# Mamba mixer of a decoder trunk: the samples' state step of a group is moved from the group's head loop to the stretch before it

### Which function is being tuned?

```python
M_GROUPS, M_HPG, M_HEAD_DIM, M_D_STATE, M_CHUNK = 4, 8, 64, 128, 128
proj = h @ w_in                                   # z, x|B|C, dt
xbc, conv_new = causal_dwconv(xbc, conv_prev, conv_w, conv_b); xbc = silu(xbc)
dt = softplus(dt_raw + dt_bias); a = -exp(a_log)
# prompt (512 tokens): chunked scan per group, y = y_diag + y_off, h_last
# samples (8 tokens, T = 1): the same recurrence in one step per head, from their own state
#   h = exp(dt * a) * h + (dt * x) B^T            (64 x 128 for each head; 8 heads a group)
#   y = h C
y = y + d_skip * x
y = y * silu(z)                                   # gate
yg = yg * rsqrt(mean(yg * yg) + EPS)              # RMSNorm over each of the 4 groups
out = (y * norm_w) @ w_out                        # h (all samples) is an output too
```

### What was edited?

The row transposes and expansions go to PSUM bank 4, after the first z projection of the group (`sample_rows`), and ScalarE's copy of the factors and VectorE's `xdt` go with them. GpSimd's own program is the same; it starts when `xdt` and the rows are there. VectorE's sums move: for g >= 1, samples 0 to 5 between the output additions, the token multiplies and the chunk states, and 6 and 7 at heads 1 and 2; for g = 0, samples 0 and 1 before the head loop and the rest at heads 1 to 6. The sync engine's queue is put in a matching order: stores and loads of states between the weight loads.

```diff
@@ -1828,29 +1828,51 @@
                         load_state(k)
                     for n in range(4):
                         ahead(n)
+                    def state_step(k):
+
+                        g, b = divmod(k, B)
+                        sp.wait_ge(S["ms_new"], k + 1)
+                        if b == 2:
+                            load_rows(g, 3)
+                        sp.dma_start(ssm(o[11][0, b], g), ms_b[:, k % NR, :, :]).then_inc(S[f"ms_st{k % NR}"], 16)
+                        if k + NR - 1 < MG * B:
+                            load_state(k + NR - 1)
+
                     for g in range(MG):
-                        for unit in table_units(g):
-                            if unit[3] == 0:
-                                ahead(slot_of(unit))
-                            if g >= 1 and unit[2:] == (0, 0):
-                                for q in range(2):
-                                    ahead(o_slot(g - 1, q))
+                        ahead(M_SLOT[("z", g, 0)])
+                        if g >= 1:
+                            ahead(o_slot(g - 1, 0))
+                        else:
+                            ahead(M_SLOT[("z", g, 1)])
                         sp.wait_ge(S["exs_cp"], g + 1)
                         sp.dma_start(brow[g].rearrange("(b n) -> b n", b=B), bsr[:, :]).then_inc(S["bs_st"], 16)
                         sp.wait_ge(S["bs_st"], 16 * (g + 1))
                         for j in range(3):
                             load_rows(g, j)
-                        for hd in range(HPG):
-                            k = g * B + hd
-                            unit = head_unit(g, hd)
-                            if unit and unit[3] == 0:
-                                ahead(slot_of(unit))
-                            sp.wait_ge(S["ms_new"], k + 1)
-                            if hd == 2:
-                                load_rows(g, 3)
-                            sp.dma_start(ssm(o[11][0, hd], g), ms_b[:, k % NR, :, :]).then_inc(S[f"ms_st{k % NR}"], 16)
-                            if k + NR - 1 < MG * B:
-                                load_state(k + NR - 1)
+                        if g >= 1:
+                            state_step(g * B)
+                            ahead(o_slot(g - 1, 1))
+                            state_step(g * B + 1)
+                            state_step(g * B + 2)
+                            if g + 1 < MG:
+                                ahead(M_SLOT[("z", g, 1)])
+                            state_step(g * B + 3)
+                            state_step(g * B + 4)
+                        else:
+                            for b in range(2):
+                                state_step(b)
+                        if g + 1 < MG:
+                            ahead(M_SLOT[("x", g + 1, 0)])
+                        for b in range(5 if g >= 1 else 2, B):
+                            if b == 5 and g == 0:
+                                ahead(M_SLOT[("x", g + 1, 1)])
+                            state_step(g * B + b)
+                        if g + 1 < MG:
+                            if g >= 1:
+                                ahead(M_SLOT[("x", g + 1, 1)])
+                            ahead(M_SLOT[("x", g + 1, 2)])
+                        else:
+                            ahead(M_SLOT[("z", g, 1)])
                         sp.wait_ge(S["ho_cp"], g + 1)
                         sp.dma_start(ssm(o[6][0, 0], g), hout[:, :, :]).then_inc(S["ho_st"], 16)
                     for q in range(2):
@@ -1997,6 +2019,19 @@
                         pe.matmul(PS[:, 6, 0:T - P], sel[:, 1, i:i + 1].to_broadcast([P, P]), rowsR[:, P:T],
                                   start=True, stop=True).then_inc(S["exp_bc"], 1)
 
+                    def sample_rows(g):
+
+                        if g >= 1:
+                            pe.wait_ge(S["dec_exp"], g * HPG)
+                        xc = xcs[:, g % 2, :, :]
+                        for j in range(2):
+                            ins = pe.transpose(PS[0:B, 4, j * MN:(j + 1) * MN], xc[:, GB + j, T:NT], ident[:, :])
+                        pe.wait_ge(S["smp_exp"], 1)
+                        for j in range(GB):
+                            ins = expand(PS[:, 4, 2 * MN + j * 2 * B:2 * MN + (j + 1) * 2 * B], g * HPG + 2 * j,
+                                         smp[:, :])
+                        ins.then_inc(S["exs_mm"], 1)
+
                     for g in range(MG):
                         xc = xcs[:, g % 2, :, :]
                         units = table_units(g)
@@ -2024,17 +2059,21 @@
 
 
                         between(0)
+                        pe.wait_ge(S["silu_done"], NX * (g + 1))
+                        if g == 0:
+                            pe.wait_ge(S["tot"], 2)
+                        sample_rows(g)
                         between(1)
                         if g >= 1:
                             for q in range(2):
                                 project_out(g - 1, q)
-                        pe.wait_ge(S["silu_done"], NX * (g + 1))
                         if g >= 1:
                             pe.wait_ge(S["ysd_done"], g)
                             pe.wait_ge(S["ho_cp"], g)
                         else:
                             pe.wait_ge(S["tot"], 7)
                             pe.wait_ge(S["dcol_in"], 2)
+                        pe.wait_ge(S["exs_cp"], g + 1)
                         for t in range(NTT):
                             ins = pe.transpose(PS[:, 6, t * P:(t + 1) * P], xc[:, GB, t * P:(t + 1) * P], ident[:, :])
                         ins.then_inc(S["bt_tr"], 1)
@@ -2059,14 +2098,6 @@
                         chunk_state(3)
 
                         pe.wait_ge(S["s_done"], (g + 1) * NTT - 1)
-                        for j in range(2):
-                            ins = pe.transpose(PS[0:B, 6, j * MN:(j + 1) * MN], xc[:, GB + j, T:NT], ident[:, :])
-                        pe.wait_ge(S["smp_exp"], 1)
-                        for j in range(GB):
-                            ins = expand(PS[:, 6, 2 * MN + j * 2 * B:2 * MN + (j + 1) * 2 * B], g * HPG + 2 * j,
-                                         smp[:, :])
-                        ins.then_inc(S["exs_mm"], 1)
-                        pe.wait_ge(S["exs_cp"], g + 1)
                         exp_bc(g, 0)
                         pe.wait_ge(S["s_done"], (g + 1) * NTT)
 
@@ -2186,6 +2217,13 @@
                     for g in range(MG):
                         units = table_units(g)
                         both(units[0])
+                        act.wait_ge(S["exs_mm"], g + 1)
+                        if g >= 1:
+                            act.wait_ge(S["bs_st"], 16 * g)
+                            act.wait_ge(S["ms_y"], B * g)
+                        act.activation(bsr[:, :], PS[0:B, 4, 0:2 * MN], ACT.Copy)
+                        act.activation(exs[:, :, :], PS[:, 4, 2 * MN:2 * MN + GB * 2 * B]
+                                       .rearrange("p (j c) -> p j c", j=GB), ACT.Copy).then_inc(S["exs_cp"], 1)
                         both(units[1])
                         if g >= 1:
                             for q in range(2):
@@ -2198,12 +2236,6 @@
                             .then_inc(S["cb_done"], 1)
                         for unit in units[2:]:
                             both(unit)
-                        act.wait_ge(S["exs_mm"], g + 1)
-                        if g >= 1:
-                            act.wait_ge(S["bs_st"], 16 * g)
-                        act.activation(bsr[:, :], PS[0:B, 6, 0:2 * MN], ACT.Copy)
-                        act.activation(exs[:, :, :], PS[:, 6, 2 * MN:2 * MN + GB * 2 * B]
-                                       .rearrange("p (j c) -> p j c", j=GB), ACT.Copy).then_inc(S["exs_cp"], 1)
 
                         def decays(hd):
 
@@ -2396,11 +2428,13 @@
                         dve.wait_ge(S["ysd_done"], g + 1)
                         ch(dve.reciprocal(grs[:, :], sdev[:, :]))
 
-                    def add_out(g, q):
+                    def add_out(g, q, middle=None):
 
                         n = o_slot(g, q)
                         lo_static(dve, N0 + n + 1)
                         for j in range(4):
+                            if middle and j == 2:
+                                middle()
                             if j < 3:
                                 dve.wait_ge(S["uo_mm"], 6 * g + 3 * q + j + 1)
                             else:
@@ -2453,33 +2487,43 @@
                             dve.tensor_tensor(hT[:, t, :], hT[:, t, :], PS[:, 6 + t % 2, 0:GC], ALU.add)\
                                 .then_inc(S["s_done"], 1)
 
+                        def sample_y(*samples):
+                            for b in samples:
+                                k = g * B + b
+                                dve.wait_ge(S["ms_prod"], k + 1)
+                                dve.tensor_reduce(ysm[:, :, b], ms_t[:, k % 2, :, :], AX.X, ALU.add)\
```

(30 more changed lines are left out.)

### What did one profiled run look like?

The page is one execution under the profiler, slowest core; times in us unless marked ns, Lnnn a source line. Parts: engine busy times, 40 slices in busy tenths (PEclk is TensorE's granted clock), DMA queues, the critical chain, the costliest instruction groups (busy, mean ns, idle before and its releaser), DMA issues.

```text
span 2476.3 us, 45867 instructions
## 1 busy us (share of the span) xinstructions
PE 2313.3 (93%) x18817; PEld 2208.3 (89%) x18817; DVE 1634.4 (66%) x1921; ACT 849.1 (34%) x1041; POOL 421.7 (17%) x323
## 2 busy tenths in 40 slices
PE   5999999998779999999999999999898978999998
PEld 5999999885569999999999999988787857999998
DVE  5666575678856666576666576777777758757563
ACT  5333232214434333234333233343434324423223
POOL 2000003580002000002000004070615264000002
PEclk8999999997999999999999999999999998999999
DMA  3242425572612242423242324242433322242422
GB/s 112 66 115 83 111 75 172 154 221 75 200 53 74 68 115 85 113 74 103 69 118 77 111 76 116 69 129 81 120 90 97 96 86 79 60 126 70 118 77 78
DMA packets 412887, 248.56 MB, mean 100 GB/s; under 512 B 12658, under 2 KB 387802, under 8 KB 412688
## 3 DMA queue, kind: packets, MB, share of 16 engines
q1 hardware_dynamic: 412279, 246.28, 34.9%
q10 hardware_dynamic: 460, 0.20, 0.0%
HBM read 232.48 MB, written 14.61 MB: 100 GB/s over the span
## 4 chain that ended last, share of the span: by engine, by line
PE 70%; DVE 15%; ACT 5%; POOL 4%; issue 3%; DMA 2%; SPq 0%; ACTq 0%; DVEq 0%; POOLq 0%
PE PS L239 46%; PE PS L744 15%; POOL prod L1135 3%; DVE wl L216 2%; PE PS L1347 2%; ACT wh L212 2%; DVE cbuf L1499 1%; DVE xcs L2313 1%; PE PS L2118 1%; PE PS L1310 1%; DVE rstd L303 1%; PE PS L1293 1%; DMA raw<-in_ffn_up_dram 1%; PE PS L1226 1%; DVE xcs L2495 1%
## 5 line engine op out<-in xcount | busy, mean ns | idle before, releaser
L239 PE MATMUL PS<-hh,wh 128*128 128x260 f32 (+1 forms) x2512 | 520.2, 289 | 32.1 <-DVE hl L285 12.2
L239 PE MATMUL PS<-hh,wl 128*128 128x260 f32 (+1 forms) x2512 | 511.2, 285 | 0.0
L239 PE MATMUL PS<-hl,wh 128*128 128x260 f32 (+1 forms) x2512 | 511.0, 285 | 0.0
L216 DVE TENSOR_TENSOR wl<-raw,wh 128x2048 fp32r<-128x2048 f32 (+2 forms) x187 | 342.5, 1831 | 152.3 <-ACT wh L212 150.9
L239 PEld LDWEIGHTS PS<-hh,wh 128*128 128x128 f32 (+1 forms) x2512 | 393.3, 191 | 46.0 <-issue 35.1
L239 PEld LDWEIGHTS PS<-hl,wh 128*128 128x128 f32 (+1 forms) x2512 | 392.9, 191 | 0.2
L239 PEld LDWEIGHTS PS<-hh,wl 128*128 128x128 f32 (+1 forms) x2512 | 392.1, 191 | 0.2
L212 ACT ACTIVATE wh<-raw 128x2048 fp32r<-128x2048 f32 (+2 forms) x187 | 266.5, 1425 | 299.0 <-PE PS L239 265.5
L276 POOL TENSOR_TENSOR sqr<-xT 128x520 f32 (+1 forms) x47 | 51.5, 1096 | 1616.7 <-DVE xT L915 1394.9
L239 PE MATMUL PS<-hid_h,wh 128*128 128x260 f32 x1408 | 285.4, 284 | 2.1 <-DVE hid_l L909 2.1
L239 PE MATMUL PS<-hid_h,wl 128*128 128x260 f32 x1408 | 283.9, 283 | 0.0
(11 more groups left out here) (357 smaller groups left out, 4550.8 us busy)
## 6 DMA issues: line engine op xcount, KB each, us to landing
raw<-in_ffn_gate_dram SPq DMA_DIRECT2D x88, 512.0 KB, 4.0
raw<-in_ffn_up_dram SPq DMA_DIRECT2D x88, 512.0 KB, 5.2
raw<-in_ffn_down_dram SPq DMA_DIRECT2D x128, 256.0 KB, 3.0
raw<-in_m_in_proj_dram SPq DMA_DIRECT2D x40, 512.0 KB, 5.3
raw<-in_ffn_down_dram SPq DMA_DIRECT2D x64, 192.0 KB, 2.6
page<-in_cache_sb_v_dram SPq DMA_DIRECT2D x48, 256.0 KB, 3.0
raw<-in_ab_in_proj_dram SPq DMA_DIRECT2D x20, 512.0 KB, 5.3
ms_b<-in_state_ssm_dram SPq DMA_DIRECT2D x32, 256.0 KB, 3.1
```

Source lines behind the costliest of these rows:

```text
L216: dve.tensor_tensor(wl[:, p, 0:cols], raw[:, p, 0:cols], wh[:, p, 0:cols].bitcast(F32), ALU.subtract).then_inc(w_ready, 1)
L239: ins = pe.matmul(out, x[:, k0, c:c + m], y[:, k, half * H2:(half + 1) * H2], start=k == 0 and a == 0, stop=k == nk - 1 and a == 2)
```

### How fast was the old version?

| what | value |
|---|---|
| device time, three runs | 2475.62 us (2472.68 to 2477.56) |
| the profiled execution | 2476.3 us span |
| PE busy | 2313.3 us (93%) |
| VectorE (DVE) busy | 1634.4 us (66%) |
| ScalarE (ACT) busy | 849.1 us (34%) |
| GpSimd (POOL) busy | 421.7 us (17%) |
| chain that ended last, by engine | PE 70%, DVE 15%, ACT 5%, POOL 4%, issue 3%, DMA 2% |

### What happened to the run time?

The kernel now needs 1.1% less time.

The kernel with the change takes 2449.38 us (median of 4 runs, 2445.85 to 2454.11), beside 2476.59 us for the kernel before on the same chip: a ratio of 0.9889, 95% interval 0.9875 to 0.9903, or 27 us less. The profiled executions stand 24.0 us apart (2476.3 and 2452.3 us).

What follows compares the result with a forecast made beforehand. It took TensorE to bound groups 1 and 2's table stretches and GpSimd's chain of state steps the last group's loop. Terms -10 - 6 - 1 - 2 + 3 = -16 us gave 2459 us, in 8 of 10 cases 2447 to 2470.

Steps and rivals of the forecast that it cites:

- in groups 1 and 2 TensorE's stretch would gain 3 us each: Head loops of groups 1 and 2: convolution taps shorten without GpSimd beside them; of TensorE's 8 us idle, 3 us gained each.
- the last group gains 10 us: Last group's loop: the chain of state steps sets the pace; moving steps out lifts most of a 14.4 us wait, 10 us.
- group 0 gains 1 us: Group 0: with only two state steps moved, a gain of 1 us.
- 0.5 us for each group for the earlier copy of the factors: Way to the first head: taking the copy of the factors out gains about 0.5 us per group, 2 us in all.
- 1 us back for GpSimd in each table stretch: Table stretches (z and output projections): GpSimd now shares them, VectorE has slack; 1 us lost for each of three groups.
- The way to the other side that it named: Table stretches: sums wait for GpSimd, PSUM banks free late, some 6 us in each of three groups; 2484 us, no separate chance.

### Why was the prediction right, and short by eleven microseconds?

**The main cause.** GpSimd's state steps, running in the head loops (from a group's first y product to its mean) beside VectorE, made VectorE's own instructions longer, and VectorE there decided when TensorE could go on. The change took GpSimd out of these loops (in group 0 five of its eight steps stayed), and they became 27.7 us shorter together, with TensorE's idle time in them down from 37.3 to 10.1 us; the kernel went from 2476.6 to 2449.4 us. In the kernel before, with GpSimd's steps cut to almost nothing and everything else left where it was, the loops took 55.9, 56.4, 56.0 and 38.8 us, against 64.1, 63.3, 63.8 and 48.3 before (60.9, 55.6, 56.3 and 39.0 with the change), and the kernel 2445.4 us. With only VectorE's sums left out and GpSimd's steps whole it took 2463.6 us, and the first three loops stayed at 60.5 to 60.9 us.

**How GpSimd slows VectorE.** By the runs it is its reading: with the steps replaced by fills that only write, 33 us of them in each loop, the first three loops took 55.6 to 56.3 us, the kernel 2448.0 us, and a convolution tap 751 ns, as without GpSimd, against 988 ns beside its reading steps (a run in which it reads without writing was not made). And only VectorE's instructions with two inputs in SBUF grew; a sum with one input took 679 ns beside the steps and 681 without them, an evacuation with one input in PSUM 693 and 696. The Trainium skill, page "SBUF — State Buffer", section "Who interferes with whom", has this rule: a VectorE instruction with two SBUF inputs contends with a GpSimd instruction that reads SBUF, and not with one that only writes. The trace and the run with fills agree, with the numbers just given. The Trainium skill also says on that page, in the section "SBUF: two separate sides", that whichever of the two starts first has the shared ports for its whole instruction and the other blocks fully. The small tap on 128x8 bears that out: 223 ns alone, 1066 ns on average beside GpSimd, about 0.85 us of waiting for an instruction of GpSimd that takes 1.05 us or more.

**The steps of the forecast.**

- It said that in groups 1 and 2 TensorE's stretch would gain 3 us each, as one tap of 1.65 us shortens to 0.78. The mechanism was right and the size wrong: the loops gained 7.7 and 7.6 us. It had read that TensorE was idle for 8 of 70 us there, and took less than half of it for VectorE's. The list of waits said more: TensorE's two largest waits, 20.6 and 13.2 us over the four groups, both end on work of VectorE or on squares that follow it. The tap of 1.65 us was one of the longest (the mean fell from 988 to 750 ns), but all of VectorE's two-input instructions shrank, not the taps alone: VectorE's busy time fell by 15.5 us in the loop of group 2, 4.0 of them sums. TensorE's idle time there fell from 7.6 to 0.8 us.
- It said that the last group gains 10 us, as the chain of steps sets the pace there. The loop gained 9.3 us. The chain did set the pace, with GpSimd busy for 44.6 of 48.3 us, but the chain was itself stretched: eight steps of 5.6 us where an undisturbed one takes 4.7. With the sums and VectorE's wait for the steps left out, beside steps that still read, the loop took 44.3 us, 4.0 less than before. With every wait and sum in place but fills of 4.2 us a step, whose chain took 33.3 us, it took 39.7 us, 8.6 less. So the contention, which the forecast did not count in this group, was the larger part, and that the number came out so near is partly luck.
- It said that group 0 gains 1 us, with two steps moved. Three steps ran ahead of the loop. TensorE's idle time in the loop fell by 5.5 us, but its busy time rose by 2.3 us at a lower granted clock (0.95 before, 0.92 with the change), so the loop gained 3.2 us. It also began 2.1 us later, and not for GpSimd's sake: from the last `sdev` ahead of the mixer to the first y product it was 82.3 us before, 84.8 with the change and 84.6 with the change and GpSimd's steps cut; which part of the change costs this no run set apart. That the net of 1.1 us is near the forecast is luck.
- It counted 0.5 us for each group for the earlier copy of the factors and 1 us back for GpSimd in each table stretch, with five sums and five or six steps moved there. In each of groups 1 to 3 six sums and seven and a half steps moved (30 of GpSimd's 32 instructions). Counted with the same matmuls before and after, the three stretches went from 61.1, 61.0 and 56.0 us to 62.5, 62.5 and 60.3; with the change but GpSimd's steps cut they were 60.7, 60.5 and 56.7. So without GpSimd the stretches changed by -0.4, -0.6 and +0.7 us, near the half microsecond forecast in the first two, and GpSimd's price was 1.8, 2.1 and 3.6 us instead of 1 (1.0, 1.5 and 3.1 us of it TensorE's idle time, the rest its busy time).
- It left out the mean at the end of a loop. As TensorE no longer stands still ahead of it (for 5.3, 3.8 and 3.8 us before), its 16 matmuls ran at a granted clock of 1.00 instead of 0.64 to 0.69, and the time from the first of them to the z projection became 2.1, 1.8 and 1.8 us shorter. That is 5.7 us of the 7.2 that the table stretches lost.
- The way to the other side that it named, output additions held up by sums that wait for GpSimd, did not come true: in group 2's table stretch TensorE waited 1.3 us for these additions, against 0.5 before, but 1.3 us as well with GpSimd's steps cut.

Forecast were 16 us and measured 27 (24.0 between the two profiled executions); 2449.4 us is inside the range of 2447 to 2470, near its lower end. The term that was too small is that of groups 1 and 2: 6 us, and 15.3 measured.

### What carries over to other kernels?

An engine for which nobody is seen waiting, as GpSimd in the first three loops here, can still set the pace, by making another engine's instructions longer. Compare the mean time of the same instruction in stretches with and without GpSimd, form by form, before pricing a move. Put GpSimd's reading work where VectorE has slack or reads PSUM, and price it there too: in the table stretches, TensorE's own, it still cost 1.8 to 3.6 us each. Where TensorE is idle ask who ended the wait: if it is the lengthened engine, nearly the whole idle time may be had (here 6.4 of 7.3 us and 6.8 of 7.6).

### What did the runs show of the hardware?

A VectorE tap on 128x8, 0.22 us of work, took 1.07 us on average beside GpSimd's reading instructions: of the forms compared the smallest lost the most by its ratio, 4.8 times against 1.3 to 1.5. The delay goes both ways. In the kernel before, GpSimd's first multiply of a step took 1.05 us alone and up to 3.10 us beside VectorE (timeline of group 2, GpSimd, and VectorE's weight split):

```profile
1874.97 1.05 POOL L1896 TENSOR_TENSOR ms_t<-xdt,bcs 128x512 f32<-128x512 f32 x1 [70.20 <-DMA bcs<-brow]
...
1902.42 1.27 POOL L1902 TENSOR_TENSOR ms_t<-ms_b,bcs 128x512 f32<-128x512 f32 x1
...
1902.83 3.02 DVE L216 TENSOR_TENSOR wl<-raw,wh 128x2048 fp32r<-128x2048 f32 x1 [2.05 <-ACT wh L212]
...
1903.65 3.10 POOL L1896 TENSOR_TENSOR ms_t<-xdt,bcs 128x512 f32<-128x512 f32 x1
```

The two lost time in turn. The weight split, 2.29 us alone, began while GpSimd's instruction of 1.27 us was running and took 0.73 us longer; GpSimd's next multiply began while the split was running and took 2.05 us longer, until about 0.9 us after the split's end.
